# Gates and expert products laid out in memory with each partition's four experts side by side

**Profile.** How to read it: one execution, slowest core, us unless ns; L and a number is a source line. 1 busy time by engine, 2 the same in 40 slices (tenths; PEclk the granted TensorE clock), 3 DMA queues, 4 the chain that set the end, 5 groups by cost and what they waited for, 6 DMA issues and landing times.

```text
span 3052.1 us, 35450 instructions
## 1 busy us (share of the span) xinstructions
PE 2885.9 (95%) x12704; PEld 2311.8 (76%) x12704; DVE 2101.2 (69%) x2897; ACT 711.4 (23%) x888; POOL 1733.7 (57%) x1029
## 2 busy tenths in 40 slices
PE   7999999999899999999999999999998999999996
PEld 6887777778767888888888888888875666666664
DVE  6006754431468887788788888888577788778778
ACT  1003410010222222222222222223232323222221
POOL 5666654546224367888888888888154333333330
PEclk9999999999999999999999999999998999999998
DMA  5222272242159898999999999999898999999996
GB/s 215 97 88 97 96 270 97 79 166 96 63 209 375 341 364 312 333 332 327 334 331 345 347 343 339 336 346 343 341 349 347 400 358 361 360 400 355 369 378 253
DMA packets 231967, 861.42 MB, mean 282 GB/s; under 512 B 56272, under 2 KB 135248, under 8 KB 138960
## 3 DMA queue, kind: packets, MB, share of 16 engines
q0 software_dynamic: 96256, 402.90, 36.1%
q1 hardware_dynamic: 88944, 400.58, 34.9%
q10 hardware_dynamic: 46688, 57.03, 5.3%
HBM read 809.97 MB, written 50.46 MB: 282 GB/s over the span
## 4 chain that ended last, share of the span: by engine, by line
PE 40%; POOL 17%; issue 15%; DVE 10%; DMA 9%; DVEq 5%; ACTq 2%; ACT 1%; SPq 0%; POOLq 0%
POOL gate_d L706 10%; DMA ring<-peer_v 4%; PE psum L1322 3%; PE psum L1324 3%; PE psum L1323 3%; PE psum L1302 3%; POOL ring L686 3%; PE psum L1304 3%; PE psum L1303 3%; DMA work<-products,work 2%; DVE lo L997 2%; DVE vg L1127 2%; POOL big L686 2%; PE psum L1548 2%; PE psum L1458 2%
## 5 line engine op out<-in xcount | busy, mean ns | idle before, releaser
L545 ACT ACTIVATE hi<-ring 128x1024 fp32r<-128x1024 f32 (+1 forms) x416 | 422.3, 1038 | 1264.2 <-PE psum L1516 512.2
L706 POOL DMA_INDIRECT gate_d<-work x256 | 565.5, 2209 | 79.6 <-issue 77.7
L997 DVE TENSOR_TENSOR lo<-ring,hi 128x1024 fp32r<-128x1024 f32 (+1 forms) x416 | 498.2, 1203 | 132.1 <-ACT hi L545 112.7
L1514 PE MATMUL psum<-src_high,hi 128*128 128x384 f32 x1536 | 527.9, 344 | 31.5 <-DVE lo L997 31.5
L1515 PE MATMUL psum<-src_low,hi 128*128 128x384 f32 x1536 | 515.7, 336 | 0.0
L1516 PE MATMUL psum<-src_high,lo 128*128 128x384 f32 x1536 | 515.4, 336 | 0.0
L686 POOL DMA_INDIRECT ring<-peer_v,work x128 | 180.0, 1406 | 362.2 <-DVE vg L1127 288.7
L1550 PE MATMUL psum<-hi,ab_high 128*128 128x512 f32 x768 | 321.3, 418 | 53.7 <-DVE lo L997 51.9
L1507 PE MATMUL psum<-big,ring 128*128 128x384 f32 x1024 | 335.4, 486 | 0.0
L673 POOL TENSOR_TENSOR w_low<-ring,w_high 128x1024 fp32r<-128x1024 f32 x128 | 316.2, 2470 | 18.9 <-issue 0.2
L1514 PEld LDWEIGHTS psum<-src_high,hi 128*128 128x128 f32 x1536 | 289.9, 189 | 46.1 <-DVE lo L997 40.9
(11 more groups left out here) (239 smaller groups left out, 4736.7 us busy)
## 6 DMA issues: line engine op xcount, KB each, us to landing
ring<-u_units SPq DMA_DIRECT2D x128, 1024.0 KB, 7.5
ring<-peer_v SPq DMA_DIRECT2D x128, 1024.0 KB, 8.7
ring<-w_units SPq DMA_DIRECT2D x79, 1024.0 KB, 4.8
products<-mid ACTq DMA_DIRECT2D x32, 768.0 KB, 12.6
gate_d<-big ACTq DMA_DIRECT2D x16, 1024.0 KB, 13.4
big<-gate_d SPq DMA_DIRECT2D x24, 512.0 KB, 9.1
big<-products SPq DMA_DIRECT2D x24, 512.0 KB, 11.0
vg<-x_tok ACTq DMA_DIRECT2D x4, 1024.0 KB, 11.5
```

What stands on the lines that cost most here:

```text
L545: act.activation(hi4[:, slot % 4, 0:used], wslot[slot // 2][:, half * HALF:half * HALF + used], ACT.Copy).then_inc(hi_done, 1)
L706: pool.indirect_dma_start(gate_d, bass.IndirectOffsetOnAxis(st_s[side][:, j:j + 1], 0), val_s[side][:, j:j + 1], None, compute_op=ALU.add) ...
L997: dve.tensor_tensor(lo4[:, slot // 2, half, 0:used], wslot[slot // 2][:, cols], hi4[:, slot % 4, 0:used].bitcast(F32), ALU.subtract).then_ ...
L1514: pe.matmul(dst, wh, src_high[:, kt, P:SEQ], start=(kt == 0), stop=False)
```

**Old kernel.**

| What | Value |
|---|---|
| Time, median of 3 | 3044.52 us |
| The profiled execution: time / span | 3053.85 us / 3052.1 us |
| Granted TensorE clock, mean | 0.98 of 2.4 GHz |
| Busy share PE / DVE / ACT / POOL | 95% / 69% / 23% / 57% |
| DMA, whole span | 861.42 MB, 282 GB/s, 231967 packets |
| Stretch of products (chunks 0 to 31) | about 1040 to 2160 us |
| Stretch of expert outputs | about 2160 to 3010 us |

**Task.**

```python
# SEQ = 512 tokens, D = 2048, N_KEYS = 128, 16,384 experts, 8 heads, K = 16, all float32
def peer(xb, w_pq, sub_keys, peer_u, peer_v):        # a block of 128 tokens
    q = (xb @ w_pq).reshape(128, 8, 2, 128)
    s1 = jnp.einsum('thd,hnd->thn', q[:, :, 0], sub_keys[:, 0])
    s2 = jnp.einsum('thd,hnd->thn', q[:, :, 1], sub_keys[:, 1])
    v1, i1 = lax.top_k(s1, K)
    v2, i2 = lax.top_k(s2, K)
    cand = (v1[..., :, None] + v2[..., None, :]).reshape(128, 8, K * K)
    vs, ci = lax.top_k(cand, K)
    expert = take(i1, ci // K) * N_KEYS + take(i2, ci % K)
    gates = jax.nn.softmax(vs, axis=-1)
    act = jax.nn.gelu(jnp.einsum('thkd,td->thk', peer_u[expert], xb))
    return jnp.einsum('thk,thkd->td', gates * act, peer_v[expert])
```

**Change tried.** In both arrays the order of experts within a chunk changes from (block m, key p) to (key p, block m), so that what one partition writes or reads of a chunk is one run: 4 KB of gates, 4 KB of products for tiles 2 and 3. Tile 1's products go to an array of their own, in runs of 2 KB. ScalarE writes them with eight activations a chunk in place of four, and two stores in place of one. The scattered and gathered positions are computed by added VectorE instructions in `choose`.

```diff
--- before.py
+++ after.py
@@ -195,7 +195,7 @@
         gslot = [ring[:, 0, :], ring[:, 1, :], rows[:, 1, :], big[:, (KT + FULL_K) * SEQ:2 * KT * SEQ]]
         late_slot = gslot
         acc0 = rows[:, 0, :]
-        p_stage = mid[:, 0:4 * TDP].rearrange("p (m t) -> p m t", m=4)
+        p_stage_1, p_stage_23 = mid[:, 0:4 * P], mid[:, 4 * P:12 * P]
 
 
         temps = work[:, D:2 * D]
@@ -215,6 +215,7 @@
         val_s = [st[5], st[6]]
         gates0, act_u, act_g, wgt, act_v = st[7], st[8], st[9], st[10], st[11]
         col = spare[:, 448:451]
+        e1p, block4, low2 = spare[:, 512:640], spare[:, 640:656], spare[:, 656:672].bitcast(U32)
 
 
         ab_raw, ab_low, ab_high = [], [], []
@@ -337,10 +338,12 @@
         keys_d = nc.dram_tensor("keys_d", (P, TT * KT * NKEYS), F32, kind="Internal").ap()
         keys_v = keys_d.rearrange("p (t u n) -> p t u n", t=TT, u=KT)
         keys_g = keys_d.rearrange("p (g n) -> p g n", n=2 * NKEYS)
-        products = nc.dram_tensor("products", (EXPERTS * TDP, 1), F32, kind="Internal").ap()
-        products_c = products.rearrange("(c m p t) a -> c p m (t a)", m=4, p=P, t=TDP)
+        products_1 = nc.dram_tensor("products_1", (EXPERTS * P, 1), F32, kind="Internal").ap()
+        products_1c = products_1.rearrange("(c p n) a -> c p (n a)", p=P, n=4 * P)
+        products_23 = nc.dram_tensor("products_23", (EXPERTS * 2 * P, 1), F32, kind="Internal").ap()
+        products_23c = products_23.rearrange("(c p n) a -> c p (n a)", p=P, n=8 * P)
         gate_d = nc.dram_tensor("gate_d", (EXPERTS * 2 * P, 1), F32, kind="Internal").ap()
-        gate_c = gate_d.rearrange("(c m p t) a -> c p m (t a)", m=4, p=P, t=2 * P)
+        gate_c = gate_d.rearrange("(c p n) a -> c p (n a)", p=P, n=8 * P)
         gate_z = gate_d.rearrange("(c p m t) a -> c p m (t a)", m=8, p=P, t=2 * P)
         peer_v_b = peer_v.rearrange("(b p) d -> b p d", p=P)
         out_v = out.rearrange("b (t p) d -> (b t) p d", p=P)
@@ -377,7 +380,7 @@
 
             def load_ab(c, n):
                 sp.dma_start(ab_raw[n][0], gate_c[c]).then_inc(ab_landed[n], 16)
-                sp.dma_start(ab_raw[n][1], products_c[c][:, :, P:TDP]).then_inc(ab_landed[n], 16)
+                sp.dma_start(ab_raw[n][1], products_23c[c]).then_inc(ab_landed[n], 16)
 
             def fetch_before(u):
                 for m in range(len(GROUPS)):
@@ -394,7 +397,7 @@
             for n in range(2):
                 sp.wait_ge(scattered[n], 16 * K * HEADS)
             sp.wait_ge(chosen_all, 1)
-            sp.wait_ge(p_stored, 16 * 2)
+            sp.wait_ge(p_stored, 32 * 2)
             load_ab(0, 0)
             for s in range(NW):
                 load_v(0, s)
@@ -403,7 +406,7 @@
             sp.dma_start(late_cp, keys_g[:, bass.ds(HEADS + 2, 1), :].rearrange("p a n -> p (a n)")
                          ).then_inc(late_landed, 16)
             load_v(1, 0)
-            sp.wait_ge(p_stored, 16 * CHUNKS)
+            sp.wait_ge(p_stored, 32 * CHUNKS)
             load_ab(2, 2)
             for s in range(1, NW):
                 load_v(1, s)
@@ -585,12 +588,15 @@
 
                 act.wait_ge(halves_done, H_PEER + 8 * c + 8)
                 if not isinstance(c, int) or c >= 1:
-                    act.wait_ge(p_stored, 16 * c)
+                    act.wait_ge(p_stored, 32 * c)
                 for m in range(4):
-                    act.activation(p_stage[:, m, :], bank(4 * b + m)[:, 0:TDP], ACT.Gelu_apprx_tanh
-                                   ).then_inc(p_copied, 1)
+                    act.activation(p_stage_1[:, m * P:(m + 1) * P], bank(4 * b + m)[:, 0:P], ACT.Gelu_apprx_tanh)
+                    act.activation(p_stage_23[:, 2 * m * P:2 * (m + 1) * P], bank(4 * b + m)[:, P:TDP],
+                                   ACT.Gelu_apprx_tanh).then_inc(p_copied, 1)
+                act.drain()
                 act.wait_ge(p_copied, 4 * (c + 1))
-                act.dma_start(products_c[c], p_stage).then_inc(p_stored, 16)
+                act.dma_start(products_1c[c], p_stage_1).then_inc(p_stored, 16)
+                act.dma_start(products_23c[c], p_stage_23).then_inc(p_stored, 16)
 
             def high_ab(c, n):
 
@@ -746,10 +752,10 @@
             stores = scatters_before(stores, SLOTS)
 
             def value(j):
-                gather(act_v[:, j:j + 1], products, st_p[:, j:j + 1], val_landed)
+                gather(act_v[:, j:j + 1], products_1, st_p[:, j:j + 1], val_landed)
 
             pool.wait_ge(staged_p, 1)
-            pool.wait_ge(p_stored, 16 * CHUNKS)
+            pool.wait_ge(p_stored, 32 * CHUNKS)
             for j in range(K):
                 value(j)
 
@@ -1055,6 +1061,16 @@
                     dve.tensor_tensor(cand.rearrange("p (k j) -> p k j", j=K), over_j(v1), over_k(v2), ALU.add)
                     dve.tensor_copy(i1f, i1)
                     dve.tensor_copy(i2f, i2)
+                    if kind >= 2:
+
+
+                        dve.tensor_scalar(low2, i1, 3, None, ALU.bitwise_and)
+                        dve.drain()
+                        dve.tensor_copy(block4, low2)
+                        dve.tensor_scalar(i1f, i1f, float(NKEYS), None, ALU.mult)
+                        dve.drain()
+                        dve.scalar_tensor_tensor(out=i1f, in0=block4, scalar=1.0 - NKEYS, in1=i1f, op0=ALU.mult,
+                                                 op1=ALU.add)
                     dve.drain()
                     dve.max(vs[:, 0:8], cand)
                     dve.drain()
@@ -1085,9 +1101,24 @@
                     dve.tensor_reduce(e1, pick1, AX.X, ALU.add)
                     dve.tensor_reduce(e2, pick2, AX.X, ALU.add)
                     dve.drain()
-                    dve.scalar_tensor_tensor(out=e1, in0=e1, scalar=float(NKEYS), in1=e2, op0=ALU.mult,
-                                             op1=ALU.add)
-                    dve.drain()
+                    if kind == 1:
+                        dve.tensor_copy(low2, e1)
+                        dve.drain()
+                        dve.tensor_scalar(low2, low2, 3, None, ALU.bitwise_and)
+                        dve.drain()
+                        dve.tensor_copy(block4, low2)
+                    if kind >= 2:
+                        dve.scalar_tensor_tensor(out=e1, in0=e2, scalar=4.0, in1=e1, op0=ALU.mult, op1=ALU.add)
+                    else:
+                        dve.scalar_tensor_tensor(out=e1, in0=e1, scalar=float(NKEYS), in1=e2, op0=ALU.mult,
+                                                 op1=ALU.add)
+                    dve.drain()
+                    if kind == 1:
+                        dve.scalar_tensor_tensor(out=e2, in0=e2, scalar=3.0, in1=e1, op0=ALU.mult, op1=ALU.add)
+                        dve.drain()
+                        dve.scalar_tensor_tensor(out=e2, in0=block4, scalar=1.0 - NKEYS, in1=e2, op0=ALU.mult,
+                                                 op1=ALU.add)
+                        dve.drain()
                 if piece == 7:
                     dve.wait_ge(exp_out, m + 1)
                     dve.reciprocal(rsum, ssum)
@@ -1100,6 +1131,7 @@
                         span = bass.ds(h * K, K)
                         dve.tensor_scalar(gates1[:, span], expo, rsum, None, ALU.mult)
                         dve.tensor_copy(e1f[:, span], e1)
+                        dve.tensor_copy(e1p[:, span], e2)
                         dve.drain()
                     else:
                         side = kind - 2
@@ -1171,7 +1203,7 @@
                 dve.drain().then_inc(staged_r, 1)
 
             def stage_values(h):
-                dve.tensor_scalar(st_p, e1f[:, bass.ds(h * K, K)], float(TDP), col[:, 0:1], ALU.mult, ALU.add)
+                dve.tensor_scalar(st_p, e1p[:, bass.ds(h * K, K)], float(P), col[:, 0:1], ALU.mult, ALU.add)
                 dve.drain().then_inc(staged_p, 1)
 
             def first_rows(x):
```

**Estimate beforehand.** The prediction took TensorE to bound the product stretch and DMA, slightly nearer than TensorE, the last stretch. About 19 us off, 6 to 7 and some 3 us back, left 9 us: 3035 us, range 3014 to 3052.

**Outcome.** About level: a run takes 0.41% less time than it did.

The kernel after takes 3033.11 us (median of 20 runs, 3023.83 to 3043.39); the kernel before, on the same chip, 3045.86 us (20 runs, 3034.69 to 3056.36). The ratio is 0.9959, with a 95% interval of 0.9948 to 0.9970: 12.7 us faster by the medians. Executions of one kernel lie some 20 us apart here, so a single trace can't carry a difference of a few microseconds in the whole span. The profiled execution of before lies 8.0 us above its median, that of after 3.7 us above. Stretches that repeat scatter less, but still by 2 to 3 us in four heads, as the traces of the experiments show.

A forecast was written before the change was run, and what follows sets the result against it.

The forecast's parts named there:

- Runs of 4 KB transfer faster: Last long stretch, gates and products read at 402 GB/s: 71 us in place of 88, 17 us less in 710.
- This transfer time passes one to one into the time, as DMA is the nearer limit of the output stretch: Last long stretch: DMA share 0.95, slightly nearer limit than TensorE; 2.4 us off each head, about 19 us for 8.
- VectorE's added instructions give back 9 to 10 us: Added VectorE work costs 6 to 7 us in the last stretch and some 3 us in the product stretch.
- The product stretch is bound by TensorE and gets some 3 us longer: 1040 to 2160 us: TensorE, busy 541.85 of 560 us, bounds it; faster stores give little, some 3 us more.

**Why the time came out close to the forecast, and the path did not.**

The prediction gave 3035 us, with a range of 3014 to 3052; the kernel takes 3033.11 us, 0.41% under the 3045.86 us of before (ratio 0.9959, 0.9948 to 0.9970). The total is near by luck in good part: the sum took 19 us off for transfers and gave 9 to 10 us back for added VectorE work, and the runs bear out neither term. In short, the main cause that the runs support is the reads in runs of 4 KB, about 0.2% (6 us) of the 0.41%; in the repeating heads at most about a quarter of the saved transfer time shows, and not all of it. How the rest divides, above all what the long stores add, stays open.

**Runs of 4 KB transfer faster.** Right in kind, and some 40% too large. 17 us of 710 were forecast from the rates of the two queues; the trace has 12 us in 700 (2.61 us per MB before, 2.52 after, at 142 MB). The Trainium skill, in "Perfetto Trace Analysis", section "DMA Optimizations", says that small DMAs, under 2 KB, have significant overhead for each transfer, and advises batching them into larger ones. Each read here is one transfer of 512 KB in short runs; taken for the runs, the queue's 12 us agree.

**This transfer time passes one to one into the time, as DMA is the nearer limit of the output stretch.** This is the step that failed. It took a DMA share of 0.95 for a bound. Four heads of that stretch take 410.44 us before, 411.12 us after, and 410.26 us with the reads alone in 4 KB runs and nothing added on any engine. Over all traces, the same four heads take 409.0 to 411.1 us in the four kernels with 4 KB reads (mean 410.0) and 410.4 to 413.0 us in the six with 1 KB reads (mean 411.8). That is 1.8 us less, or some 0.4 us a head, where 2.4 us a head were forecast; the trace of before happens to be the shortest of its six. The saved transfer time is 7 us in four heads (12 us of 700), so about a quarter of it reached the end, if as much: counted from two chunks later, the means are 409.6 and 409.8 us. In the other direction more did: with reads in runs of 512 bytes q1 needs 2.76 us per MB (0.547 x 700 / 138.86), an estimated 12.5 us more in four heads, and these take 418.1 us, 6.3 us more than the mean of 1 KB; the whole kernel takes 0.37% more (1.0018 to 1.0057).

What else sets a head's length is visible in the starts of TensorE's group of 16 four-pass matmuls, one group for each chunk. The timeline of the kernel before (start, duration):

```profile
2408.01 7.03 PE L1548 MATMUL psum<-ring,big 128*128 128x512 f32 x16
2431.65 7.03 PE L1548 MATMUL psum<-ring,work 128*128 128x512 f32 x16
2463.40 7.03 PE L1548 MATMUL psum<-ring,big 128*128 128x512 f32 x16
```

and the same chunks of the kernel after:

```profile
2417.37 7.03 PE L1580 MATMUL psum<-ring,work 128*128 128x512 f32 x16
2449.08 7.03 PE L1580 MATMUL psum<-ring,big 128*128 128x512 f32 x16
```

The long chunk of these lines takes 31.75 us before and 31.71 us after. In the four heads one chunk in four takes 31.2 to 32.0 us; the others take 23.2 to 24.2 us (once 25.6 us), and 23.2 us, the shortest spacing in every trace, is taken for TensorE's own pace. The long one is at the change of heads. There VectorE stands 8.93 us for the values gathered for tile 1, before its next work (timeline of before; in brackets the idle time and what ended it):

```profile
2442.67 0.17 DVE L1242 TENSOR_TENSOR work<-work 128x16 f32<-128x16 f32 x1 [8.93 <-DMA work<-products,work]
```

The waits of VectorE, 2280 to 2980 us (in total, times, longest), before and then after:

```profile
DVE work L1242 <- DMA work<-products,work: 67.2, 7, 11.9
DVE lo L997 <- ACT hi L545: 61.6, 20, 6.3
```

```profile
DVE work L1274 <- DMA work<-products,work: 65.3, 7, 12.4
DVE lo L1003 <- ACT hi L548: 53.1, 19, 7.8
```

Some 9 us at each head before, as many after. In the meantime VectorE makes no splits for TensorE, which waits for splits 51.1 us in total before and 46.7 us after. That the value wait is the cause of the long chunk is read from the order of the waits; it was not taken away in a run.

**VectorE's added instructions give back 9 to 10 us.** Wrong. Busy time rose by 1.1 us a head as the instruction count says, but the kernel after with these instructions left out has the ratio 0.9961 (0.9945 to 0.9978), with them 0.9959. A cost of 9 to 10 us, 0.3%, lies outside what these intervals allow; a cost up to 0.2% does not. That the instructions fall into VectorE's idle time is the likely reading.

**The product stretch is bound by TensorE and gets some 3 us longer.** Wrong in sign, as far as traces tell, and wrong on the bound. The last gelu group starts 12.9 us earlier (2192.4 against 2205.3 us), 12.9 of the 17.1 us between the two executions. TensorE's waits for the splits (1040 to 2140 us) fell from 30.4 to 19.3 us. But with only the reads of the later stretch changed, the same stretch ended at 2194.3 us with 19.1 us of such waits, so one execution proves little. The chain of this stretch runs through GpSimd's scatters (`gate_d`) and row gathers (`ring`, `big`, `rows`) more than through TensorE; the shares by line, 1040 to 2190 us, kernel before ("issue" is time in which an engine waited for nothing that the profile shows):

```profile
by line: issue 33.9%; POOL gate_d L706 26.9%; POOL ring L686 8.3%; POOL big L686 4.6%; PE psum L1507 4.5%; POOL rows L686 4.1%; PE psum L1516 3.3%; PE psum L1514 3.3%; PE psum L1515 3.2%; DMA big<-peer_v,work 1.9%; DMA rows<-peer_u,work 1.5
```

A busy share of 97% on TensorE hid that it waits for VectorE, VectorE for gathered rows and values (165.6 us before, 137.6 after, from 1040 to 2190 us), and those for GpSimd. Over the eleven traces the end of the stretch roughly follows the time that GpSimd's 256 scatters take (correlation 0.86). The earliest and the latest last gelu group, 2187.1 us (the kernel after with short stores) and 2207.1 us (long stores alone), go with:

```profile
L714 POOL DMA_INDIRECT gate_d<-work x256 | 538.2, 2102 | 79.6 <-issue 77.7
```

```profile
L706 POOL DMA_INDIRECT gate_d<-work x256 | 571.8, 2234 | 79.6 <-issue 77.7
```

No run shows what makes a scatter slower in one execution than in another.

**The main cause of the 0.41%.** No single part accounts for all of it. The main part that the runs support is the 4 KB reads, about 0.2% by two edits: the reads alone gave 0.9979 (0.9959 to 0.9999), and without them the kernel after stood at 0.9981 (0.9963 to 1.0000) in place of 0.9959. Both intervals reach to 1 or almost, but the traces point the same way: the four heads above, and the time from the last gelu group to the last four-pass group, 809.5 to 815.1 us in four kernels with 4 KB reads (mean 812.1) and 812.3 to 819.6 us in six with 1 KB reads (mean 815.4). These 3.3 us are about half of the 6 us that the times give, and not clear of the scatter.

The stores' run length is not settled: 6 KB runs alone gave 0.9971 (0.9950 to 0.9992), an edit that also moved the places of the reads, but four times as many runs as before cost nothing (1.0001), and the kernel after keeps 0.9968 (0.9949 to 0.9988) with short stores. ScalarE's split gives 0.9994 (0.9981 to 1.0006), VectorE's work nothing that can be seen. If the parts simply add, a least-squares fit to these seven ratios gives 0.20% for the reads, 0.17% for the long stores, 0.04% for the split and 0.00% for VectorE's work and the new positions, each to within 0.11 to 0.15% (a rough estimate, over different chips). They add up to the whole, so no further part is needed; but how the stores would act is open, as the trace with long stores alone has the latest end of the product stretch of all.

One pattern was noticed only afterwards: in the three executions with the new positions of scatters and gathers (the kernel after, and it with short stores or 1 KB reads) the last gelu group starts at 2187.1 to 2192.4 us, in all others at 2194.3 to 2207.1 us, and a scatter takes 2.10 to 2.17 us on GpSimd, in the others 2.14 to 2.25 us. New positions alone were not tried. Against them as a cause speaks that the kernel after with the old positions kept the whole gain (0.9961); its one trace, which ends the stretch at 2205.0 us, is of its slowest run.

**What to carry to other kernels.**

A DMA share of 0.95 does not make saved transfer time count in full: here about a quarter of it did, if as much. Look first for the pace of the repeating unit, here three chunks near TensorE's 23.2 us and one of 31.7 us behind a gather, and cost the saving on that. Test a suspected transfer in both directions, as 1 KB to 4 KB gave 0.2% and 1 KB to 512 bytes cost 0.37%. Compare a repeating stretch over all traces at hand: one pair showed no shorter heads, the means of ten traces differ by 1.8 us in four. When a change gains 0.4% and executions scatter by 0.7%, single edits need more runs than the whole, and parts of 0.1 to 0.2% may remain unassigned.

**What the runs showed of the hardware.**

- Transfer time by run length, for the reads of gates and products on q1 from 2280 to 2980 us. Estimated from the rows, with the stream of peer_v taken at q0's rate (2.49 us per MB in the trace of before): 3.8 us per MB in runs of 512 bytes, 3.1 at 1 KB, 2.7 at 4 KB, so 264, 326 and 376 GB/s. The Trainium skill, in "DMA: Bandwidth & Descriptors", section "Why small descriptors are slow (HBM only)", names a fixed overhead for each packet and a fixed amount of descriptor data for each operation as the reasons; the falling cost from 512 bytes to 4 KB agrees in direction, and no run here separates the two reasons.
- The stores on q10 from 1040 to 2140 us: 3.89 us per MB in runs of 384 bytes (0.082 x 1100 / 23.17), 3.13 at 768 bytes, 2.81 in the kernel before, with 1,536-byte runs of products, and 2.48 with runs of 6 KB. None of this shows in the kernel's time except for the 6 KB runs, and there not beyond doubt.
- The product stretch, the same in three kernels that differ only in the reads behind it (runs of 1 KB, 4 KB and 512 bytes), ended at 2205.3, 2194.3 and 2200.7 us. From the last gelu on, six kernels with the same reads of 1 KB spread by 7 us, from 812.3 to 819.6 us.
- 256 scatters of 128 gates took GpSimd 2.10 to 2.25 us each, a mean that differs by 7% between executions, and the end of the product stretch roughly went with it.
